# Expert stages of a two-block transformer on one core: slots paired by rank, routing tile by tile, lists by one-hot products, gathers in a burst

**Profiler page.** One profiled execution on the slowest core, in us unless ns is written; L12 is line 12 of the kernel. 1 busy time (PEld: TensorE's weight loads), 2 busy tenths in 40 slices (PEclk: granted clock), 3 DMA queues, 4 the chain that ended last, 5 costly groups with the idle time before them and its releaser, 6 DMA issues.

```text
span 3229.7 us, 27244 instructions
## 1 busy us (share of the span) xinstructions
PE 2587.5 (80%) x10332; PEld 1401.0 (43%) x10332; DVE 901.6 (28%) x1722; ACT 304.2 (9%) x696; POOL 178.7 (6%) x159
## 2 busy tenths in 40 slices
PE   6888994877778477857777749857887999998999
PEld 3435652322323144522223217625644774445844
DVE  1764423101010046320101112565242210283201
ACT  2212110000000011100000001120010100101000
POOL 0630001000000000010000000200000000000000
PEclk9986586999998876779999989867685999999999
DMA  9490025999999621179999955010000444323342
GB/s 359 157 368 7 1 80 212 413 427 427 427 428 428 266 93 59 77 295 425 427 427 427 428 239 182 13 59 1 1 1 23 157 156 144 121 103 121 138 155 91
DMA packets 140236, 675.17 MB, mean 209 GB/s; under 512 B 10064, under 2 KB 20464, under 8 KB 113904
## 3 DMA queue, kind: packets, MB, share of 16 engines
q1 hardware_dynamic: 120816, 625.64, 48.5%
q0 software_dynamic: 8160, 24.17, 2.0%
q10 hardware_dynamic: 11168, 24.12, 1.9%
HBM read 645.56 MB, written 28.34 MB: 209 GB/s over the span
## 4 chain that ended last, share of the span: by engine, by line
PE 64%; DMA 20%; DVE 8%; issue 4%; ACT 2%; SPq 1%; POOL 0%; DVEq 0%; POOLq 0%; ACTq 0%
PE bank L294 61%; DMA big<-in_ex_down 14%; DMA big<-in_mod_w 2%; PE bank L630 1%; DVE big L297 1%; DMA big<-results,bigi 1%; DMA big<-in_ex_gate 1%; SPq L248 1%; DMA big<-in_w_in_ab 1%; PE bank L1298 1%; DVE big L476 0%; DVE big L732 0%; PE bank L771 0%; DMA h_rows<-big 0%; SPq L1195 0%
## 5 line engine op out<-in xcount | busy, mean ns | idle before, releaser
L294 PE MATMUL bank<-big 128*64 128x512 f32 (+11 forms) x9308 | 2419.5, 521 | 459.3 <-issue 192.4
L294 PEld LDWEIGHTS bank<-big 128*128 128x128 f32 (+4 forms) x9308 | 1264.5, 184 | 1527.0 <-issue 1280.6
L1466 DVE COPY big<-bank 128x512 f32<-128x512 f32 x34 | 23.5, 692 | 566.1 <-PE bank L1320 566.1
L1458 DVE TENSOR_TENSOR big<-big,bank 128x512 f32<-128x512 f32 x34 | 36.8, 1081 | 378.3 <-PE bank L294 378.3
L297 DVE SCALAR_TENSOR_TENSOR big<-big 128x512 f32<-128x512 f32 (+6 forms) x136 | 124.9, 976 | 1.1
L1519 ACT ACTIVATE big<-bank 128x512 f32<-128x512 f32 x68 | 36.9, 595 | 699.7 <-PE bank L294 699.7
L467 PE MATMUL bank<-big 128*128 128x128 f32 x176 | 29.2, 325 | 75.8 <-DVEq L279 75.8
L584 DVE TENSOR_TENSOR big<-big,bank 128x512 f32<-128x512 f32 x16 | 11.0, 687 | 275.4 <-PE bank L294 275.4
L1298 PE MATMUL bank<-big 128*128 128x128 f32 x272 | 38.9, 288 | 51.5 <-DMA big<-h_rows,bigi 51.5
L2192 DVE TENSOR_SCALAR big<-bank 128x256 f32<-128x256 f32 x64 | 27.2, 425 | 164.6 <-PE bank L294 164.6
L1298 PEld LDWEIGHTS bank<-big 128*128 128x128 f32 x272 | 30.6, 146 | 77.7 <-DMA big<-h_rows,bigi 51.8
(11 more groups left out here) (241 smaller groups left out, 1076.6 us busy)
## 6 DMA issues: line engine op xcount, KB each, us to landing
big<-in_ex_gate SPq DMA_DIRECT2D x68, 2048.0 KB, 19.6
big<-in_ex_up SPq DMA_DIRECT2D x68, 2048.0 KB, 19.2
big<-in_ex_down SPq DMA_DIRECT2D x68, 2048.0 KB, 19.5
big<-in_mod_w SPq DMA_DIRECT2D x24, 2048.0 KB, 17.5
big<-in_w_up SPq DMA_DIRECT2D x16, 2048.0 KB, 9.1
big<-in_w_down SPq DMA_DIRECT2D x16, 2048.0 KB, 7.7
results<-big ACTq DMA_DIRECT2D x38, 512.0 KB, 11.2
big<-in_w_in_ar SPq DMA_DIRECT2D x7, 2048.0 KB, 8.9
```

Of the source, the lines that this page charges most:

```text
L294: return pe.matmul(out, lhsT, rhs, start=start, stop=stop, skip_group_check=True)
L1458: dve.tensor_tensor(hid[:, s, :].rearrange("t (c p) -> t c p", p=P), ex[:, s, :].rearrange("t (p c) -> t c p", p=P), psum[1][:, :].rearran ...
```

**Starting point.**

| | before |
|---|---|
| time, median of 3 | 3231.95 us (3227.74 to 3235.93) |
| profiled execution | 3231.42 us, its span 3229.7 us |
| PE busy | 2587.5 us (80%) |
| DVE busy | 901.6 us (28%) |
| ACT busy | 304.2 us (9%) |
| POOL busy | 178.7 us (6%) |
| layer 0: last normalised tile ready | about 476 us |
| layer 0: first row transposes (L1298) to the end of the last down matmuls | 533.7 to 1113.1 us |
| layer 0: next stage's first matmul | 1160.2 us |
| layer 1: last normalised tile ready | about 1356 us |
| layer 1: first row transposes to the end of the last down matmuls | 1403.0 to 1918.3 us |
| layer 1: next stage's first matmul | 1947.2 us |
| layer 0: 8 list scatters (L1227) | one every 1.27 us, from 514.6 us |
| layer 1: write of the rows, in the chain of waits | 12.4 us, from 1376.1 us |
| layer 0: result gathers (L1260), a pair of them | one pair every 7.2 us |
| VectorE per tile of that combine (L1493, L297, L1497, L1498, L458, L476) | 0.75, 1.28, 1.23, 1.23, 0.75, 4 x 0.34 us |

**Task.**

```python
def _moe(h, grp_w, grp_b, exp_w, exp_b, w_gate, w_up, w_down):
    n_tok, d = h.shape
    tok_idx = jnp.arange(n_tok)
    g_logits = (h @ grp_w).astype(jnp.float32) + grp_b.astype(jnp.float32)
    g_sel = jnp.argmax(g_logits, axis=-1)
    g_w = jax.nn.softmax(g_logits, axis=-1)[tok_idx, g_sel]
    e_logits = ((h @ exp_w).astype(jnp.float32) + exp_b.astype(jnp.float32)).reshape(n_tok, N_EXPERT_GROUPS, EXPERTS_PER_GROUP)[tok_idx, g_sel]
    e_p, e_i = lax.top_k(jax.nn.softmax(e_logits, axis=-1), TOP_K_INNER)
    wts = (g_w[:, None] * e_p / jnp.sum(e_p, axis=-1, keepdims=True)).reshape(-1)
    eid = (g_sel[:, None] * EXPERTS_PER_GROUP + e_i).reshape(-1).astype(jnp.int32)
...
    def run(args):
        tok, wt, e = args
        xb = h_pad[tok]
        hid = jax.nn.silu(xb @ w_gate[e]) * (xb @ w_up[e])
        return (hid @ w_down[e]) * wt[:, None]
```

**Modification.**

1. In layer 0 the experts are ranked by their count. Expert 0 and the 15 next largest get 96 slots, the 16 others 32 slots, and a block is one of the former and one of the latter; PE computes it as four 32-column tiles, three with the first expert's weights and one with the second's. What passes 96 or 32 goes to extra blocks of 128 slots of one expert, and their number is rounded up to an even one. Layer 1 keeps 64 and 64. The second expert's first weights are loaded when its number is known.
2. A `Router` follows the normalisation tile by tile, one tile behind it: PE computes the logits and the row transposes, VectorE picks the experts, ScalarE copies the rows and starts their write.
3. The lists are no longer scattered to memory and fetched: two one-hot matrices (position in the block, block) are multiplied on PE, and GpSimd copies a column of the product.
4. After the last block all gathers of the results are issued in one burst into a buffer in the weight ring; the first weighting is done by ScalarE.
5. The extra result rows (24 blocks in place of 12) are zeroed in the attention stage by SyncE's queue, not in the convolution stage by ScalarE's. The two input panels of the second attention stage are loaded one stage earlier. The second block is taken out of PE's loop.

```diff
+                    if k >= 3 and self.follow:
+                        self.follow.dve(k - 3)
...
+                    if k >= 3 and self.follow:
+                        self.follow.act(k - 3)
...
+
+                def evacuated(k):
+                    pe.wait_ge(dve_banks.freed.sem, self.claimed[k][0])
+                    pe.wait_ge(act_banks.freed.sem, self.claimed[k][1])
...
+                    if k >= 3 and self.follow:
+                        evacuated(k - 3)
+                        self.follow.pe(k - 3)
...
-        extra_of_layer = (8, 4)
+        extra_of_layer = (16, 8)
...
+                norm.follow.before = outs[0]
+                norm.follow.load()
+                if not windowed:
+                    dve_to_sp.wait(sp)
+                    for res, more in zip(results_of_layer, extra_of_layer):
+                        for h in range(D // 256):
+                            sp.dma_start(res[NEXP // 2 * P:(NEXP // 2 + more) * P, 256 * h:256 * h + 256]
+                                         .rearrange("(m p) n -> p m n", p=P), mid(zero, more))\
+                                .then_inc(results_zeroed.sem, 16)
+                            results_zeroed.sent += 16
...
                 if not windowed:
+                    dve.wait_ge(results_zeroed.sem, results_zeroed.sent)
...
+                for n in [pn] + early_panels:
+                    load_panel(n)
...
+                sp.wait_ge(panel_used.sem, self.before)
+                sp.dma_start(self.rt_w, krows(d["rt_w"][self.i])).then_inc(self.loaded, 16)
...
+            def act(self, k):
+                for h in range(2):
+                    b = act_banks.take(act)
+
+                    A(act.activation(self.h_row[:, k, :].rearrange("t (c m) -> t c m", c=KC)[:, :, 64 * h:64 * h + 64],
+                                     b[:, :].rearrange("t (m c) -> t c m", c=KC), ACT.Copy), act_banks.freed)
+                act.dma_start(self.h_dram[P * k:P * k + P, :], self.h_row[:, k, :]).then_inc(self.h_written, 16)
...
+            HALF_CAP = P // 2
+            BIG_CAP, SMALL_CAP = 96, 32
+            RANKED, BIGS = NEXP - 1, NEXP // 2 - 1
+            pairs_min, extra_max = NEXP // 2, extra_of_layer[i]
+            pairs_max = pairs_min + extra_max
+            assert extra_max >= 2 * nt * P // ((SMALL_CAP if ranked else HALF_CAP) + 1) // (2 if ranked else 1)
...
+            halves = [(0, slice(0, HALF_CAP)), (1, slice(HALF_CAP, P))]
+            uneven = [(at // BIG_CAP, slice(at, at + SMALL_CAP)) for at in range(0, P, SMALL_CAP)]
+            columns = uneven if ranked else halves
...
-                nb = n_blocks(sp)
+                def first_use(k, half, e):
+                    if 2 * k + half in owners:
+                        sp.wait_ge(panel_used.sem, owners[2 * k + half] + 1)
+                    if i:
+                        sp.wait_ge(pe_done.sem, i)
+                    if isinstance(e, int):
+                        sp.dma_start(wflat[k][half], weights[k][e]).then_inc(w_full[k][half], 16)
+                    else:
+                        load(k, half, e)
...
+                for k in range(3):
+                    for half in range(1 if ranked else 2):
+                        first_use(k, half, half)
+                if ranked:
+                    dve_to_sp.wait(sp)
+                    e = sp.value_load(bigi[0:1, PARTNER:PARTNER + 1], min_val=0, max_val=NEXP - 1)
+                    for k in range(3):
+                        first_use(k, 1, e)
+                dve_to_sp.wait(sp)
+                nb = n_blocks(sp)
+
+                def second(half):
+                    return sp.value_load(expert_ids[0:1, 2 + half:3 + half], min_val=0, max_val=NEXP - 1)
+                for k, free in ((0, g_ps), (1, u_ps)):
+                    e = [second(half) for half in range(2)]
+                    sp.wait_ge(free, 1)
+                    for half in range(2):
+                        load(k, half, e[half])
...
             def pool_part():
-                if i == 0:
-                    G(pool.memset(zeros_i, 0))
-                pool.dma_start(lists.rearrange("(p a) o -> p (a o)", p=P), zeros_i[:, 0:pairs_max]).then_inc(lists_ready, 16)
-                pool.wait_ge(lists_ready, 16)
                 dve_to_pool.wait(pool)
-                for k in range(nt):
-                    for j in range(2):
-                        c = j * nt + k
-                        pool.indirect_dma_start(out=lists, out_offset=bass.IndirectOffsetOnAxis(ap=slot_i[:, c:c + 1], axis=0),
-                                                in_=token_i[:, k:k + 1], in_offset=None).then_inc(lists_ready, 16)
-                pool.wait_ge(lists_ready, 16 * (1 + 2 * nt))
-                pool.wait_ge(h_written, 16)
...
+                pool.wait_ge(h_written, 16 * nt)
 
                 def fetch(b, s, free):
-                    if free is not None:
+                    if free is None:
+                        pool.tensor_copy(list_i[s], lists_i[:, b:b + 1]).then_inc(list_full[s], 2)
+                    else:
                         pool.wait_ge(xT_ps, free)
                         pool.sem_inc(pool_passed, 1)
-                    pool.dma_start(list_i[s], lists_b[bass.ds(b, 1)].rearrange("b p o -> (b p) o"))\
-                        .then_inc(list_full[s], 16)
-                    pool.wait_ge(list_full[s], (b - s) * 8 + 16)
+                        pool.tensor_copy(list_i[s], lists_i[:, bass.ds(b, 1)]).then_inc(list_full[s], 2)
...
                 for k in range(nt):
-                    if k >= 2:
-                        dve_to_pool.wait(pool)
                     for j in range(2):
                         c = j * nt + k
-                        pool.indirect_dma_start(out=yg[:, 2 * (k % 2) + j, :], out_offset=None, in_=results,
+                        pool.indirect_dma_start(out=yg[:, k, j, :], out_offset=None, in_=results,
                                                 in_offset=bass.IndirectOffsetOnAxis(ap=slot_i[:, c:c + 1], axis=0))\
-                            .then_inc(y_back, 16)
-                    pool.wait_ge(y_back, 32 * (k + 1))
-                    tell(G, pool_to_dve)
+                            .then_inc(y_back[k], 16)
...
-                        for j in range(4):
-                            ins = pe.transpose(b[:, P * j:P * j + P], hT[:, 4 * h + j, P * k:P * k + P], ident)
-                        full(dve_banks, ins)
-
                 dve_to_pe.wait(pe)
                 b = dve_banks.claim(pe)
-                for k in range(nt):
-                    for m in range(k + 1):
-                        mm(b[:, NEXP * k:NEXP * k + NEXP], const("before") if m == k else ones, both[:, m, :],
-                           m == 0, m == k)
-                for k in range(nt):
-                    ins = mm(b[:, NEXP * nt:NEXP * nt + NEXP], ones, both[:, k, :], k == 0, k == nt - 1)
+                flat = both.rearrange("p k e -> p (k e)")
+                mm(b[:, 0:NEXP * nt], const("before"), flat, True, False)
+                for m in range(nt):
+                    if m + 1 < nt:
+                        mm(b[:, NEXP * (m + 1):NEXP * nt], ones, mid(both[:, m, :], nt - 1 - m), False, m == nt - 2)
+                    ins = mm(b[:, NEXP * nt:NEXP * nt + NEXP], ones, both[:, m, :], False, m == nt - 1)
                 full(dve_banks, ins)
-                dve_to_pe.wait(pe)
-                nb = n_blocks(pe)
+                b = dve_banks.claim(pe)
+                for c in range(2 * nt):
+                    dve_to_pe.wait(pe)
+                    ins = mm(b[:, 0:pairs_max], sel[:, c, :], pair_hot[:, c, :], c == 0, c == 2 * nt - 1)
+                full(dve_banks, ins)
+                dve_banks.settled(pe)
...
+                        for half, r in columns:
                             ins = mm(psum[k][r, :], xgT[:, s, c, r], wbuf[k][half][:, c, :], c == 0, c == KC - 1)
                     ins.then_inc((g_ps, u_ps)[k], 1)
...
+                gate_up(1, 1, 0)
+                hidT_of(0, 0)
+                gate_up(1, 1, 1)
+                dve_to_pe.wait(pe)
+                nb = n_blocks(pe)
+                xT(2, 0)
+                down(0, 0)
+                with pe.Fori(2, nb - 2, 2) as b:
...
-                V(dve.tensor_scalar(extra, counts, float(CAP), None, ALU.is_gt))
-                for m in range(2, nt * P // CAP):
-                    V(stt(extra, counts, float(CAP * m), extra, ALU.is_gt, ALU.add))
+                V(dve.tensor_copy(counts, b[:, NEXP * nt:NEXP * nt + NEXP]))
+                if ranked:
+
+                    key, own = starts[:, 1:], slice(1, NEXP)
+                    V(stt(key, counts[:, own], float(NEXP), iota[:, own], ALU.mult, ALU.subtract))
+                    V(dve.tensor_tensor(greater, mid(key, RANKED), last(key, RANKED), ALU.is_gt))
+                    V(dve.tensor_reduce(rank[:, own], greater, AX.X, ALU.add))
```

(93 more changed lines are left out.)

274 lines of the change are left out of this document (125 added, 149 removed).

**After the run.** Faster: a run takes 3.5% less time than it did.

| | before | after |
|---|---|---|
| time, median | 3232.09 us (3227.74 to 3235.93) | 3118.66 us (3114.81 to 3121.97) |
| ratio | | 0.9649, 95% interval 0.9632 to 0.9666 |
| profiled execution | 3231.42 us, its span 3229.7 us | 3120.09 us, its span 3118.3 us |

A forecast was written before the change was run, and what follows sets the result against it. Both expert stages were taken as bound by weight traffic. Blocks 64, entries 18 and 16, exits 5 and 2 us sum to 105 us, 3232 - 105 = 3127 us, range 3095 to 3195 us.

The forecast's parts named there:

- the two entries: From last normalised tile to first row transposes: layer 0 from 57.8 to about 40 us, layer 1 from 47 to about 31.
- two expert blocks fewer in layer 0: Layer 0's expert blocks: 96 and 32 slots paired by rank fit 16 blocks, not 18, 64 us less.
- 31.9 us a block, bound by the loads: Both expert stages: bound by weight traffic, a block costing 31.9 us.
- the tensor engine waits 23.9 us for a down panel: Layer 0's blocks: the tensor engine waits about 23.9 us for a down panel; three blocks span 95.7 us.
- Four 32-column tiles cost no time: Expert blocks: four 32-column tiles run in 0.43 us, like two 64-column tiles, with some 8 us of slack per block.
- A little: Entry: the split norm pipeline gives a little of the gain back; no size given.
- the late write of the normalised rows: Entry of layer 1: the late row write took 12.4 us, within the 16 us expected there.
- The ranking: Entry of layer 0: ranking gives some of the entry's gain back; no size given.
- The exits: After each layer's last block: about 5 us less in layer 0 and 2 us less in layer 1.
- the burst saves only one pass and the wait: Exits: VectorE has about 6.5 us of work per tile, so the burst saves one 0.75 us pass and the wait.
- The risk that was named: Layer 0's block count: four or more extra blocks need 20 or 22; 3319 us at 22; slower given 0.06.

**Why the prediction was right, and where it was off.**

The prediction was 3127 us; 3118.66 us was measured, inside its range of 3095 to 3195 us. The total came out nearer than its terms: the stretches that hold the two entries gave 50.4 us where the entries had been forecast at 34, and two stretches that the change hardly touches took 10.7 us back in the traced executions.

**The main cause is two expert blocks fewer in layer 0.** With 96 and 32 slots paired by rank, the 32 experts' lists fit 16 blocks where 64 and 64 slots with half blocks for the overflow needed 18. The stretch of layer 0's blocks went from 579.5 to 516.3 us: 63.2 of the 113.4 us. With only the block count of the new kernel set back to 18, the stretch was 578.3 us and the time 3177.32 us. With 64 and 64 slots in the new kernel it ran 20 blocks, since each overflow now takes a whole block, and took 3229.04 us, which can't be told from the kernel before. The prediction had 64 us for this term.

**A block costs what its weights cost.** The step "31.9 us a block, bound by the loads" held: 31.84 us in the changed kernel. Its reading that the tensor engine waits 23.9 us for a down panel did not: that is the time of the load from issue to landing in the chain of waits, and PE computes during most of it. Before, PE was busy for 447 of the 579 us, so it idled 132 / 18 = 7.3 us a block. The windows view (window, its length, then busy us and instructions of PE, PEld, DVE, ACT and POOL, granted clock, DMA share, GB/s) of layer 0's blocks, before and after:

```profile
534.00:1113.00 579.00, 447.15 (x1944) 168.94 (x1943) 53.56 (x72) 29.24 (x52) 25.74 (x33) 0.92 0.95 400
```

```profile
511.00:1028.00 517.00, 402.72 (x3266) 137.44 (x3266) 47.66 (x64) 27.34 (x48) 16.01 (x28) 0.91 0.94 395
```

PE ran 68% more instructions in a stretch that is 11% shorter, at the same DMA share and about the same GB/s. "Four 32-column tiles cost no time" was right for a reason that the kernel before already showed in its conditioning matmuls.

**The entries gained more than forecast: this is the term that was mis-sized.** The forecast was 18 us for layer 0 and 16 us for layer 1. Measured from the output projection on, layer 0's entry lost 25.9 us. In layer 1 the time from the last normalised tile to the first row transposes fell from 47.1 to 26.1 us, 21.0 us. The two terms fell short by 8 and 5 us. One number under the forecast was misread too: the last tile of layer 0 was ready at 467.5 us in the kernel before, not at about 476 us, so that the entry from there was 66.2 us and not 57.8 us. Timeline rows of the kernel before:

```profile
466.02 1.51 ACT L487 ACTIVATE big<-bank,big 128x128 f32<-128x128 f32 x4
...
470.08 13.84 PE L294 MATMUL bank<-big 128*128 128x36 f32 x64 [4.65 <-DMA big<-in_rt_w]
...
487.64 0.23 ACT L571 ACTIVATE big<-big 128x32 f32<-128x32 f32 x1 [20.11 <-DVEq L279]
493.45 0.20 ACT L571 ACTIVATE big<-big 128x4 f32<-128x4 f32 x1 [5.58 <-DVEq L279]
...
494.55 5.77 DVE L1396 COPY big<-bank 128x512 f32<-128x512 f32 x8
...
500.53 6.18 PE L294 MATMUL bank<-big 128*128 128x32 f32 x28 [1.56 <-DVEq L279]
```

PE waited for the router's weights until 470.1 us, made all logits until 483.9 us, then VectorE picked for all tiles until about 494.5 us, copied the rows until 500.3 us, and only then were the tokens counted. In the kernel after, the last tile was ready at 477.2 us, and its own steps are all that is left behind the normalisation:

```profile
477.20 3.63 PE L294 MATMUL bank<-big 128*128 128x36 f32 x16 [1.64 <-DVE big L477]
...
483.82 0.19 DVE L1179 TENSOR_TENSOR big<-big 128x32 f32<-128x32 f32 x1
...
484.33 3.60 PE L294 MATMUL bank<-big 128*128 128x128 f32 x16 [1.74 <-DVEq L279]
```

From there to the first row transposes it is 34.3 us in place of 66.2. But the last tile came 72.4 us behind the start of the output projection in place of 66.4 us, since the routing now runs between the tiles; with the routing put behind the normalisation it was 66.4 us again. "A little" for the split normalisation was 6.0 us, and 31.9 - 6.0 leaves the 25.9 us.

**What the entry of layer 0 is made of.** One-hot lists in place of scatters: with the scatters and fetches put back it was 10.0 us longer, and the whole kernel 11.8 us. Interleaving the routing with the normalisation: with the routing put behind it, 5.5 us longer in the trace and 3120.29 us in time, no difference that the time resolves. The row copies on ScalarE: 3.2 us in the trace, with both put back 3119.22 us. Against these stands the ranking: without it the entry was 6.9 us shorter (99.8 against 106.7 us). The runs account for 10.0 + 5.5 + 3.2 - 6.9 = 11.8 of the 25.9 us. Each was made from the changed kernel, so that the terms need not add up: in the run with the scatters the last one landed 6.5 us after its issue, beside the second expert's weight loads, and 2.5 us after it in the kernel before, where nothing ran beside it. The other 14 us I read from the traces alone: no wait for the router's weights behind the last tile (the logits began at 470.1 us before, and at 465.4 us, with the same normalisation ahead of them, in the run that had only the routing and the copies put back), picks made tile by tile under the next tile's logits (10.6 us from the end of the last logits to the end of the last picks before, 3.2 us in that run), and a counting step of 16 records in 3.6 us in place of 28 in 6.2 us. They sum to 4.7 + 7.4 + 2.6 = 14.7 us. In both traces the output projection starts at 401.2 us, and VectorE begins to read the counts at 506.8 us before and at 492.3 us in that run, 14.5 us apart. None of the three was tried by itself.

**What the entry of layer 1 is made of.** Here the forecast took 12.4 us for the late write of the normalised rows, as the chain of waits had it. From issue to landing that write took 18.9 us. DMA issues of the kernel before from 1376 to 1403 us, then its timeline:

```profile
h_rows<-big SPq DMA_DIRECT2D x1, 1024.0 KB, 18.9
lists<-bigi POOLq DMA_INDIRECT x4, 6.3
...
1376.13 0.38 SPq L1183 DMA_DIRECT2D h_rows<-big  x1
...
1388.79 0.96 POOL L1227 DMA_INDIRECT lists<-bigi  x1 [0.30 <-issue]
1396.23 0.58 POOL L1240 DMA_DIRECT2D bigi<-lists  x1 [6.48 <-issue]
```

The write was issued behind the layer's first six weight loads (from 1356.6 us), and the DMA share was 0.99 from 1358 to 1385 us; it and the last scatter both landed at about 1395.0 us, and only then could GpSimd fetch a list. In the kernel after, the first weight loads are issued by 1255 us, before the last tile is ready; the rows are written per tile from 1265.7 us and each half lands in 2.6 us:

```profile
h_rows<-big ACTq DMA_DIRECT2D x2, 512.0 KB, 2.6
```

From the start of the counting step to the first gather of rows it is 10.9 us in place of 22.5 us, 11.6 of the 21.0 us. With only the scatters put back, layer 1's stretch grew by 4.8 us: the last scatter then landed in 2.1 us, not in 6.2. The earlier loads and row writes were not tried by themselves.

**The ranking costs more than its VectorE steps.** The forecast named it as giving some of the gain back and put no number on it. From the first of its steps (488.3 us) to the cast of the partner's number (491.5 us) it is 3.2 us, two of them passes of 961 elements at 1.16 us, and about 1 us of further steps follows. The rest of the 6.9 us is the first gather of rows. It runs beside the three loads of the partner's weights (the partner is the second expert of the first block), which can be issued only when the partner is known. Chain of waits, kernel after:

```profile
504.25 7.10 DMA big<-h_rows,bigi
```

and with 64 and 64 slots, where all first weights were loaded early:

```profile
497.15 4.47 DMA big<-h_rows,bigi
```

With the ranking kept and the scatters put back, the gather came 10 us later, and took 4.18 us: the loads beside it make the difference, not the ranked lists.

The Trainium skill, "DMA: Bandwidth & Descriptors", section "Anatomy of one DMA — SWDGE (gpsimd) path", puts such a transfer at about 2.0 us plus the bytes over 436 GB/s, which I work out as an estimate of 3.2 us for these 0.5 MB. The 4.5 us measured in an otherwise quiet stretch, issue included, is above that, and the 7.1 us beside weight loads more so; the measured times decide.

**The exits came out as forecast:** 5.8 and 2.9 us against 5 and 2 us. VectorE is the limit there, as said: its passes follow one another with hardly a gap once the first pair of rows has landed.

```profile
1042.88 1.28 DVE L297 SCALAR_TENSOR_TENSOR big<-big 128x1024 f32<-128x1024 f32 x1 [37.57 <-ACTq L279]
1044.20 1.23 DVE L1556 TENSOR_TENSOR big<-big 128x1024 f32<-128x1024 f32 x1
...
1045.46 1.23 DVE L1557 TENSOR_TENSOR big<-big 128x1024 f32<-128x1024 f32 x1
...
1046.91 1.28 DVE L297 SCALAR_TENSOR_TENSOR big<-big 128x1024 f32<-128x1024 f32 x1 [0.23 <-DVE big L1557]
```

But the reason "the burst saves only one pass and the wait" was too small in the trace. In the changed kernel three panels of the next stage are loaded beside the gathers, in the kernel before one was. Chain of waits of the kernel before, its first two pairs of gathers:

```profile
1118.97 8.02 DMA big<-results,bigi
1129.03 5.14 DMA big<-results,bigi
```

With the gathers issued pair by pair in the changed kernel the pairs took 8.40, 8.05, 6.00 and 5.64 us, against 8.02, 5.14, 5.09 and 5.05 us in the kernel before: the first pair is about as slow in both, and the later ones are slower beside the added panels (during the second pair the DMA share was 1.05 against 0.62). The exit of layer 0 was then 9.2 us longer in the trace than with the burst (46.0 against 36.8 us, from the first gather on). The burst hides a cost that the early loads bring. The times of that run don't show the 9 us (median 3118.41 us), so its worth in the whole is open.

**What was given back.** In the two traced executions 3.6 us before the first attention's end and 7.1 us in the second block, both in code that the change hardly touches. Without them the stretches gain 122.2 us. Both lie within the spread between executions: in seven traces of changed kernels, with the same work in these stretches, the first attention's output projection began between 400.3 and 404.7 us, and the stretch from the second block's first matmul to the end took 1278.7 to 1289.6 us (1282.5 us before). In one place of the second block the granted clock shows 4.8 of the 7.1 us: the same 28 records of PE took 8.33 us before (from 2146.05 us) and 13.08 us after (from 2027.16 us). The windows view of the middle of them, before and after:

```profile
2151.00:2156.00 5.00, 3.37 (x18) 2.37 (x14) 4.65 (x11) 3.91 (x4) 0.00 (x0) 1.00 1.05 392
```

```profile
2032.00:2037.00 5.00, 5.00 (x16) 3.75 (x15) 3.05 (x7) 4.30 (x4) 0.00 (x0) 0.50 1.05 391
```

The granted clock was at its full 2.4 GHz in the one and at half, 1.2 GHz, in the other, behind over 11 us without a matmul in both. Why it differed is open.

**The risk that was named** was a block count of 20 or more. It is not what happened, and I could not have read the counts from the trace: this part of the forecast was a bet. The run with 64 and 64 slots shows that it was a real one: at least three overflow blocks were needed there.

**What to carry to other kernels.**

When each block costs a fixed load of weights, the count of blocks is the time: pack for fewer blocks first, and check with the real counts what a coarser overflow costs, since rounding can turn the same idea from -2 blocks into +2. Work that sits between a normalisation and a DMA-bound loop is paid in full; make it tile by tile (5.5 us here, in the trace alone), load its weights early, write its rows ahead of the large loads or well behind them, and replace round trips through memory by small products on PE. Differences of under about 5 us in a 3100 us kernel are read from stretches between common marks in the traces, and even there one execution is one sample.

**What the hardware showed that I had not expected.**

A gather of 0.5 MB depends on its neighbours: 4.2 to 4.5 us in layer 0 with no load beside it, 7.1 to 8.0 us beside three weight loads, and a pair of gathers 8.0 to 8.4 us beside panel loads against 5.1 us. A row write of 1 MB took 18.9 us behind six weight loads, and two of 0.5 MB took 2.6 us each without. An early load is not free when a small transfer on the critical path runs beside it. And 64 records on 32-column tiles took 7.11 us where 32 records of 64-column tiles took 7.11 us: doubling the instructions of PE cost nothing here.
